# Second-layer down weights side by side: one run of 8192 bytes per partition for a pair transfer, in place of two of 4096

**Profile.** The page is one execution under the profiler, slowest core; times in us unless marked ns, Lnnn a source line. Parts: engine busy times, 40 slices in busy tenths (PEclk is TensorE's granted clock), DMA queues, the critical chain, the costliest instruction groups (busy, mean ns, idle before and its releaser), DMA issues.

```text
span 3118.0 us, 36796 instructions
## 1 busy us (share of the span) xinstructions
PE 2623.2 (84%) x13179; PEld 1795.4 (58%) x13179; DVE 2053.8 (66%) x2388; ACT 1359.9 (44%) x2079; POOL 455.1 (15%) x468
## 2 busy tenths in 40 slices
PE   5999997897958999999996679888994987777773
PEld 3778785666746777777774568765672322222221
DVE  2999997876458998999995799997753211111112
ACT  5221334535647787887785522426351221121111
POOL 0220005530023010000000110015300000000000
PEclk8999998998968999999998799999996999999997
DMA  7765210025578999999997323110258999999996
GB/s 263 241 220 176 65 42 27 14 95 194 180 274 290 385 375 380 377 380 382 371 377 258 106 71 100 48 41 14 86 186 343 403 400 402 400 402 405 401 405 261
DMA packets 257917, 766.99 MB, mean 246 GB/s; under 512 B 19118, under 2 KB 107246, under 8 KB 257806
## 3 DMA queue, kind: packets, MB, share of 16 engines
q1 hardware_dynamic: 234951, 702.10, 59.5%
q0 software_dynamic: 16160, 57.81, 6.2%
q10 hardware_dynamic: 6695, 5.60, 0.5%
HBM read 727.66 MB, written 37.78 MB: 245 GB/s over the span
## 4 chain that ended last, share of the span: by engine, by line
PE 50%; DVE 23%; DMA 12%; SPq 8%; ACT 4%; issue 2%; POOL 0%; DVEq 0%; ACTq 0%; POOLq 0%
PE PS L1016 24%; DVE cacc L1749 10%; DMA wraw<-in_exp_w_gate 7%; SPq L668 7%; PE PS L974 6%; PE PS L775 5%; PE PS L1063 4%; DVE acc L1699 3%; PE PS L795 2%; PE PS L702 2%; DVE wlow L1715 2%; PE PS L958 1%; PE PS L850 1%; DMA wraw<-in_exp_w_down 1%; DVE Y L1815 1%
## 5 line engine op out<-in xcount | busy, mean ns | idle before, releaser
L1981 DVE TENSOR_TENSOR wlo<-wr,whi 128x1408 fp32r<-128x1408 f32 (+1 forms) x427 | 593.8, 1453 | 52.7 <-ACT whi L1482 52.7
L1482 ACT CAST whi<-wr 128x1408 fp32r<-128x1408 f32 (+1 forms) x432 | 508.1, 1241 | 44.2 <-PE PS L1016 38.1
L1749 DVE SCALAR_TENSOR_TENSOR cacc<-vT,par,cacc 128x783 f32<-128x783 f32 (+1 forms) x464 | 429.1, 925 | 14.2
L1063 PE MATMUL PS<-wraw,selF 128*64 128x512 f32 (+1 forms) x1536 | 330.1, 571 | 100.7 <-DMA wraw<-in_exp_w_up 60.3
L775 PE MATMUL PS<-uhi,whigh 128*128 128x512 f32 (+1 forms) x896 | 319.7, 357 | 36.5 <-DVE wlow L1715 21.8
L775 PE MATMUL PS<-uhi,wlow 128*128 128x512 f32 (+1 forms) x896 | 314.7, 351 | 0.0
L775 PE MATMUL PS<-ulo,whigh 128*128 128x512 f32 (+1 forms) x896 | 314.4, 351 | 0.0
L1063 PEld LDWEIGHTS PS<-wraw,selF 128*64 128x64 f32 x1536 | 103.7, 138 | 318.4 <-issue 179.7
L2055 DVE TENSOR_TENSOR gB<-PS,gB 64x1408 f32<-64x1408 f32 x16 | 25.9, 1617 | 358.4 <-ACT gB L1553 358.4
L2299 POOL TENSOR_TENSOR eps<-masks 128x1 f32<-128x1 f32 x64 | 39.7, 620 | 1353.4 <-DVE idg L1975 969.4
L775 PEld LDWEIGHTS PS<-uhi,whigh 128*128 128x128 f32 x896 | 174.1, 194 | 75.4 <-issue 27.7
(11 more groups left out here) (299 smaller groups left out, 4645.1 us busy)
## 6 DMA issues: line engine op xcount, KB each, us to landing
wr<-in_exp_w_gate SPq DMA_DIRECT2D x128, 704.0 KB, 7.3
wr<-in_exp_w_up SPq DMA_DIRECT2D x128, 704.0 KB, 7.4
wr<-in_exp_w_down SPq DMA_DIRECT2D x176, 512.0 KB, 5.5
wraw<-in_exp_w_gate SPq DMA_DIRECT2D x64, 1408.0 KB, 22.8
wraw<-in_exp_w_up SPq DMA_DIRECT2D x64, 1408.0 KB, 24.4
wraw<-in_exp_w_down SPq DMA_DIRECT2D x80, 1024.0 KB, 21.0
aslot<-in_ada_w SPq DMA_DIRECT2D x44, 1024.0 KB, 8.2
whalf<-in_w_in SPq DMA_DIRECT2D x80, 512.0 KB, 4.0
```

The lines of the kernel that those rows point to most:

```text
L1063: m = pe.matmul(dst(kk, b, w), x_[kk], wraw[:, slot + kk, f:f + w], start=first, stop=last[kk])
L1482: act.copy(whi[:, slot, 0:width], wr[:, slot, 0:width]).then_inc(S("hi_made"), 1)
L1749: chain(STT(a, vT[:, j, v0 + k + 1:v0 + k + 1 + vw], tap(k + 1), a, ALU.mult, ALU.add))
L1981: TT(wlo[:, slot, 0:width], wr[:, slot, 0:width], whi[:, slot, 0:width].bitcast(F32), ALU.subtract).then_inc(S("lo_made"), 1)
```

**Starting point.**

| what | value |
|---|---|
| median of three runs | 3121.82 us (3120.09 to 3122.19) |
| profiled execution | 3119.7 us, span 3118.0 us |
| TensorE busy over the span | 2623.2 us (84%) |
| VectorE, ScalarE busy | 2053.8 us, 1359.9 us |
| weight queue (q1) | 234951 packets, 702.10 MB, 59.5% of 16 engines |
| down pair transfers, second layer | 80 of 1024 KB, 21.0 us from issue to landing |

**Reference program.**

```python
def expert_choice_ffn(u, router_w, w_gate, w_up, w_down):
    b, n, d = u.shape                       # 1, 512, 1024 in the second layer
    cap = max(1, CAPACITY_FACTOR * n // N_EXPERTS)                    # 64
    affinity = jax.nn.softmax((u @ router_w).astype(jnp.float32), axis=-1)
    gate, idx = lax.top_k(jnp.swapaxes(affinity, 1, 2), cap)
    sel = jax.vmap(lambda ub, ib: ub[ib])(u, idx)
    hdn = jax.nn.silu(jnp.einsum('becd,edf->becf', sel, w_gate)) * jnp.einsum('becd,edf->becf', sel, w_up)
    out = jnp.einsum('becf,efd->becd', hdn, w_down) * gate[..., None]
    y = jax.vmap(lambda ib, ob: jnp.zeros((n, d), ob.dtype).at[ib.reshape(-1)].add(ob.reshape(-1, d)))(idx, out)
    return y.astype(u.dtype)
```

**Patch.** A new tensor `wdown` holds the 11 down rows at 1024 values each, at the place where the gate and up rows of `wraw` end. The transfer is written as one row of 2048 values per partition, on both sides. The matmuls of the down products read `wdown`. No wait, order or size of a transfer is changed.

```diff
-    wraw = at("wraw", [P, UNITS, FE], W0)
+    wraw = at("wraw", [P, GU, FE], W0)
+    wdown = at("wdown", [P, JF, D], W0 + GU * FE * 4)
...
-                        sp.dma_start(wraw[:, GU + 2 * d:GU + 2 * d + n, 0:D], src[:, 2 * d:2 * d + n, :]).then_inc(
+                        sp.dma_start(wdown[:, 2 * d:2 * d + n, :].rearrange("p j n -> p (j n)"),
+                                     src[:, 2 * d:2 * d + n, :].rearrange("p j n -> p (j n)")).then_inc(
                             S(loaded(KD + d)), 16)
...
-                def pair_product(e, p, slot, dst, x_, widths, first, last):
+                def pair_product(e, p, rows, slot, dst, x_, widths, first, last):
...
-                            m = pe.matmul(dst(kk, b, w), x_[kk], wraw[:, slot + kk, f:f + w], start=first, stop=last[kk])
+                            m = pe.matmul(dst(kk, b, w), x_[kk], rows[:, slot + kk, f:f + w], start=first, stop=last[kk])
...
-                            pair_product(e, 2 * m + mi, 2 * (2 * m + mi),
+                            pair_product(e, 2 * m + mi, wraw, 2 * (2 * m + mi),
...
-                        pair_product(e, KD + d, GU + j, lambda kk, b, w: PS[CL * kk:CL * kk + CL, 6 + b, 0:w],
+                        pair_product(e, KD + d, wdown, j, lambda kk, b, w: PS[CL * kk:CL * kk + CL, 6 + b, 0:w],
```

**Forecast.** The prediction took the DMA engines to bound the second layer's expert stage. Forty fewer runs per engine at 13 to 22 ns save 0.5 to 0.9 us per expert, 8 to 13 us over 15, giving 3112 us, range 3102 to 3121.

**After the run.** The kernel needs nearly the same time, 0.14% less.

The kernel takes 3116.7 us (median of 20 runs, 3115.43 to 3119.66) against 3121.11 us for the kernel before in the same comparison: 4.4 us or 0.14% less. The ratio is 0.9986, with a 95% interval of 0.998 to 0.9992. The profiled execution took 3116.62 us with a span of 3114.8 us, 3.2 us under the span before.

The account below looks back on a forecast made before the run.

Parts of the forecast that it names:

- The outcome held most likely: Whole kernel: faster by over 0.2%, chance 0.66, against 0.24 for within 0.2% and 0.10 for slower by over 0.2%.
- The bound: Second layer's expert stage: DMA engines limit, share 1.02 at 403 GB/s; TensorE, working 34.1 of 44.5 us, can follow.
- The count of packets: Weight queue: one packet per run plus 16 small ones per transfer, 33254 packets for 156.22 MB before the change.
- the price of a run: Saturated expert stage: each run costs an engine 13 to 22 ns beside its bytes; 40 fewer per engine per expert.
- the same sum: Run times of 5632 and 4096 bytes, less their byte time: 22 ns fixed from 424 GB/s, about 13 from 417.
- The number of experts: Second layer's expert stage: 15 experts have down loads on the saturated stretch, together saving 8 to 13 us.
- The rival: Expert stage: gather or scatter packets wait behind longer runs, 1 us per expert, about 3138 us; slower by over 0.2%: 0.10.

**Why the prediction was right about the direction and twice too large.**

The time measured, 3116.7 us, lies in the forecast range of 3102 to 3121 us and on the side forecast. But the forecast was 3112 us, 9.8 us less than before, and the measured gain was 4.4 us, 0.14%, with an interval that reaches from 0.08 to 0.2%. The outcome held most likely, faster by over 0.2%, did not come.

**The main cause of the gain:** each DMA engine moves 40 runs fewer per expert on a stretch where the DMA engines are full, and each run that went away had cost about 9 ns. A run is a stretch of bytes that lie side by side in memory and in one partition of SBUF. The saturated expert period, from one expert to the next, fell from 44.33 to 43.98 us; 0.353 us over 40 is 8.8 ns. Some 3.4 to 5.0 ns of that is a run's own: with all down runs beginning at a multiple of 256 bytes, rows side by side took 43.66 us per period and rows apart 43.80, which is 3.4 ns for each of 40 runs, and the packet records of the same two kernels give 5.0: two runs of 159.1 ns against one of 309.2, less 4.0 ns by which neighbouring records overlap. The rest is a cost of where a run begins. In this kernel every down run began 192 bytes past a multiple of 256, and the change halved how often a pair pays for that. With the rows left as they were before the change and only moved up by 64 bytes, the period fell to 43.80 us and the kernel took 3114.55 us, less than with the change. That is 0.54 us, or 6.1 ns for each of 88 runs of an engine. After the change the same shift gained 0.32 us, so the change itself had saved the other 0.22 us, 5.4 ns for each of its 40 runs; with the 3.4 that makes the 8.8. Both changes together took 3112.16 us.

**The bound was right.** It was said that the DMA engines limit the stage and TensorE would follow. Before and after, the DMA share is 1.02 through whole periods; the rate rose from 403 to 406 or 407 GB/s at 34 to 36 us of TensorE work in 44 us.

**The count of packets was right.** One run is one packet, with 16 small ones per transfer: in 400 us of the stage 27608 for 157.53 MB after, 33254 for 156.22 MB before.

**The step that failed is the price of a run.** It was put at 13 to 22 ns, from 424 or 417 GB/s where mostly gate runs of 5632 bytes moved and 408 GB/s in a tail of down runs of 4096 bytes. It is 9 ns. The two rates came from stretches that differ in more than the length of the runs. Gate and down runs all begin 192 bytes past a multiple of 256, but at the quiet start a gate run took 215.0 ns, and in stretches of a period without the other queue's transfers mostly 219.5 to 219.9 on average; a down run in the tail took 163.5 ns, where one from a multiple takes 159.1. So gate runs without the cost of their start were set against down runs with it. (At that start 0.65 of 4.24 MB were also another queue's.) With 219.6 ns the same sum would have left 14 ns, 10 less the overlap of neighbouring records, 4.0 ns. And 417 GB/s was one stretch of 4 us, where its neighbours inside a period reach from 333 to 428.

The packet records of one and the same stretch of the expert periods give the size: two runs of 4096 bytes at 163.5 ns against one of 8192 at 313.8 is 13.2 ns. Of that 4.0 ns are no gain, since the records of neighbouring packets on an engine overlap by that much: 2626 packets per engine in 485 us before come to 1.022 of the time, which is why the share reads 1.02. What is left is 9.2 ns.

**The number of experts was a little high.** Fifteen periods were counted. The full gain shows in the eleven periods from the fourth expert on, 3.88 us in all. Ahead of the fourth expert 0.90 us were won, and 0.26 us after the last period: 5.04 us in all, what 14.3 full periods give.

**The rival was half right, in another place.** It said that gathers and scatters would wait behind longer weight packets in each expert, at 1 us each. In the periods they do not: the gather's median is 7.2 us before and after. But at the start of the stage a clear of the result buffer shares the engines with the first down rows. It took 15.32 us in place of 12.35, and the first product came 1.8 us later. With only the first expert's down rows loaded as single rows of 4096 bytes, the clear took 11.99 us, the first product came back, and the kernel took 3115.11 us. This cost was not in the sum, and like the price of a run it made the forecast too large.

The Trainium skill, in "DMA: Bandwidth & Descriptors", section "How a descriptor splits into AXI transactions", says of reads that transactions start at multiples of 256 bytes, and that a run that starts past one also pays beats of 32 bytes for the bytes ahead of it. By that and the 850 MHz of its section "Where 436 GB/s comes from", 192 bytes are six beats or an estimated 7 ns. Here the side off the multiple was the one written, and the 6.1 to 6.6 ns are of that size, but the trace does not bear out a price that each run pays: at the start of the stage gate runs from 192 bytes past a multiple took 215.0 ns, as short as any. The section "Why small descriptors are slow (HBM only)" of the Trainium skill's same page names about 3 cycles per packet, an estimated 3.5 ns if they are cycles of that clock; the 3.4 to 5.0 ns measured are near it.

Open is which multiple is enough: the aligned rows also begin at a multiple of 256 but not of 512, and no run had all rows at 128. What brings the cost about is open as well. In the expert periods before, 20% of the down runs took 159 ns and 31% of the gate runs 215, with the same start as the others and as short as aligned ones. With the down runs at a multiple, the gate runs, which were not moved, also got 1.2 ns shorter on average; 128 of them per expert make some 0.15 of the 0.54 us that the shift gains.

**What to carry to other kernels.**

Where DMA engines are full, look at where runs begin in SBUF before making them longer: 64 bytes of shift gained 6.8 us here, and runs of twice the length 4.4 us, part of it because fewer runs then began past a multiple of 256. Price a run from packets of one and the same stretch, by the time that the whole period takes and not by rates of stretches with different company. Longer packets on one queue slow the transfers of another that share its engines, so see what else is on the path when they start.

**What the runs showed of the hardware.**

- Where the DMA engines are full, a run written to SBUF from 192 bytes past a multiple of 256 took 163.5 ns on average for 4096 bytes and 313.8 for 8192; from a multiple, 159.1 and 309.2 ns. Per run that is over 4 ns in its own record, and 6.1 to 6.6 ns in the period, part of it through the gate runs beside it. It is not a fixed price: runs of 5632 bytes with the same start took 215.0 ns at the start of the stage and mostly 219.5 to 219.9 on average in a period without the other queue's transfers.
- A transfer on GpSimd's queue takes longer beside longer packets of the weight queue. The second clear of the result buffer took 10.62 us beside down runs of 2048 bytes, 11.99 to 12.35 beside 4096, and 15.27 to 15.32 beside 8192. The first product came 47.21 us after the last store of the normalized rows ahead of the stage with down runs of 2048 bytes, 48.84 to 49.08 us with 4096, 50.47 to 50.71 us with 8192, and 52.89 us with gate runs of 11264 bytes as well.
- A run of 11264 bytes went through as one packet: 18597 packets for 159.02 MB. With gate runs of that length the gathers in the periods do take longer, 8.4 us in place of 7.2.
